# A transformer layer on eight cores: four adaLN gate units instead of three at the end of the weight stream, and their TensorE products ahead of the folds of the closing norm

## The edit

The total of units and bytes is the same. The number of adaLN units behind the MLP's last weight is four instead of three; the one more is taken from its place behind the `dn` units of chunk 5, and VectorE no longer sums it. TensorE's program does the products of the first three of the four before the folds of the closing norm, and only those of the last after them; before, it was one before and two after. At the start of the stream, units 31 and 32 now stand before `cq` 3 and `ckv` 3 and not behind them, so that set 3 (units 24 to 31) is complete in the stream before those two weights.

```diff
-LATE = 3
+LATE = 4
...
 def ada_after(kind, c):
 
-    if (kind, c) == STEPS[0] or kind == "dn" and c < 5:
-        return 2
-    return 1 if (kind, c) == ("dn", 5) else 0
+    return 2 if (kind, c) == STEPS[0] or kind == "dn" and c < 5 else 0
...
     for j in range(4):
-        fill(7 if j == 3 else 8)
+        fill(9 if j == 3 else 8)
         if j == 0:
             order.append(("rope", 0))
         order.extend((("cq", j), ("ckv", j)))
-    fill(1)
-    fill(6)
+    fill(5)
     weights("uq", 0, 6, 1)
...
-        late_gate(0)
+        for g in range(LATE - 1):
+            late_gate(g)
         pe.wait_ge(relu_done, CHUNKS)
         for h in (0, 1):
             pe.wait_ge(y_sq, 5 + h)
             op_ = M(ps[:, 0, 0:1], fold[:], stat[:, 32 + h:33 + h], start=h == 0, stop=h == 1)
         op_.then_inc(sq_fold, 1)
-        late_gate(1)
-        late_gate(2)
+        late_gate(LATE - 1)
```

## The computation

```python
def sublayer(x, c_act, w_ada, b_ada, g_pre, g_post, fn):
    shift, scale, gate = jnp.split(c_act @ w_ada + b_ada, 3, axis=-1)
    h = rmsnorm(x, g_pre) * (1 + scale[:, None, :]) + shift[:, None, :]
    return x + gate[:, None, :] * rmsnorm(fn(h), g_post)

def squared_relu_mlp(h, w_up, w_down):
    return jnp.square(jax.nn.relu(h @ w_up)) @ w_down

# D = 2048, 512 tokens, hidden 8192; c_act = silu(c)
x = sublayer(x, c_act, w_ada[0], b_ada[0], g_pre[0], g_post[0], attention)
x = sublayer(x, c_act, w_ada[1], b_ada[1], g_pre[1], g_post[1], squared_relu_mlp)
```

## Where the time went without the edit

| | |
|---|---|
| time, median of 3 runs | 847.7 us (847.07 to 849.27) |
| the profiled execution's own time | 851.6 us |
| its span on the slowest core (core 5) | 849.8 us |
| spans of the 8 cores | 839.2 to 849.8 us |
| busy: PE / DVE / ACT / POOL | 79% / 66% / 37% / 1% |
| read from HBM by that core | 280.07 MB, 330 GB/s over the span |
| chain that ended last | DMA 65%, PE 17%, DVE 9%, ACT 4% |

### Its profile

One profiled execution on the slowest core, in us unless ns is written; L12 is line 12 of the kernel. 1 busy time (PEld: TensorE's weight loads), 2 busy tenths in 40 slices (PEclk: granted clock), 3 DMA queues, 4 the chain that ended last, 5 costly groups with the idle time before them and its releaser, 6 DMA issues.

```text
span 849.8 us, 6792 instructions; the slowest of 8 cores (839.2 to 849.8 us)
## 1 busy us (share of the span) xinstructions
PE 674.1 (79%) x2528; PEld 410.8 (48%) x2528; DVE 563.5 (66%) x471; ACT 316.1 (37%) x327; POOL 5.0 (1%) x18
## 2 busy tenths in 40 slices
PE   7778986997898999695797758657787778787866
PEld 2533333377666774132464435334454545454543
DVE  3867765767486783228778776776666776666674
ACT  4241010131321210005464444535555575555653
POOL 1000000000000000000000000000000000000000
PEclk9778978898998999998789889889899999999999
DMA  9999999999999999999999999999999999999981
GB/s 282 340 346 349 330 336 349 345 320 340 344 344 331 339 345 347 334 343 342 345 337 335 347 342 342 335 343 341 344 338 340 339 343 338 337 340 342 340 307 45
DMA packets 39174, 281.04 MB, mean 331 GB/s; under 512 B 4387, under 2 KB 4515, under 8 KB 5158
## 3 DMA queue, kind: packets, MB, share of 16 engines
q1 hardware_dynamic: 38896, 279.82, 96.8%
q10 hardware_dynamic: 246, 0.79, 0.3%
HBM read 280.07 MB, written 0.52 MB: 330 GB/s over the span
## 4 chain that ended last, share of the span: by engine, by line
DMA 65%; PE 17%; DVE 9%; ACT 4%; SPq 2%; issue 1%; DVEq 0%; ACTq 0%
DMA raw<-w_ada 22%; DMA raw<-w_up 20%; DMA raw<-w_dn 20%; DVE acc L653 4%; DMA raw<-w_uk 4%; DVE split L832 3%; ACT split L518 3%; PE ps L1044 2%; SPq L332 2%; PE ps L1021 2%; PE ps L962 2%; PE ps L1057 2%; PE ps L984 1%; PE ps L1080 1%; PE ps L1133 1%
## 5 line engine op out<-in xcount | busy, mean ns | idle before, releaser
L832 DVE TENSOR_TENSOR split<-raw,split 128x2048 fp32r<-128x2048 f32 x111 | 253.8, 2291 | 123.4 <-ACT split L518 123.3
L518 ACT ACTIVATE split<-raw 128x2048 fp32r<-128x2048 f32 x111 | 211.6, 1911 | 175.0 <-DMA raw<-w_up 109.3
L653 DVE SCALAR_TENSOR_TENSOR acc<-raw,csil,acc 128x1024 f32<-128x1024 f32 x171 | 219.6, 1284 | 63.6 <-DMA raw<-w_ada 57.1
L1133 PE MATMUL ps<-split,small 128*128 128x512 f32 x256 | 105.8, 413 | 45.8 <-DVE split L832 45.6
L1133 PE MATMUL ps<-split,h_parts 128*128 128x512 f32 x192 | 90.3, 470 | 64.3 <-DVE split L832 61.3
L1134 PE MATMUL ps<-split,small 128*128 128x512 f32 x256 | 101.2, 395 | 0.0
L1133 PEld LDWEIGHTS ps<-split,h_parts 128*128 128x128 f32 x192 | 42.4, 221 | 96.6 <-issue 51.2
L1133 PEld LDWEIGHTS ps<-split,small 128*128 128x128 f32 x256 | 48.6, 190 | 74.7 <-issue 66.0
L1134 PE MATMUL ps<-split,h_parts 128*128 128x512 f32 x192 | 84.7, 441 | 0.0
L962 PE MATMUL ps<-raw,feat 128*128 128x512 f32 x128 | 64.6, 651 | 0.0
L1151 PE MATMUL ps<-raw,feat 128*64 128x512 f32 x128 | 58.4, 598 | 0.0
(11 more groups left out here) (172 smaller groups left out, 536.6 us busy)
## 6 DMA issues: line engine op xcount, KB each, us to landing
raw<-w_ada SPq DMA_DIRECT2D x95, 1024.0 KB, 31.6
raw<-w_up SPq DMA_DIRECT2D x64, 1024.0 KB, 33.9
raw<-w_dn SPq DMA_DIRECT2D x64, 1024.0 KB, 33.5
raw<-w_wo SPq DMA_DIRECT2D x16, 1024.0 KB, 28.5
raw<-w_uq SPq DMA_DIRECT2D x6, 1024.0 KB, 23.7
feat<-xt SPq DMA_DIRECT2D x4, 1024.0 KB, 11.5
raw<-w_cq SPq DMA_DIRECT2D x4, 1024.0 KB, 32.4
raw<-w_ckv SPq DMA_DIRECT2D x4, 1024.0 KB, 33.2
```

The source lines that it names most:

```text
L518: A(parts_of(x)[0], src, ACT.Copy).then_inc(hi_done, 1)
L653: op_ = V.scalar_tensor_tensor(out=to, in0=src[:, k], scalar=csil[:, 0, row:row + 1], in1=to, op0=ALU.mult, op1=ALU.add)
L832: V.tensor_tensor(low, src, high.bitcast(F32), ALU.subtract).then_inc(lo_done, 1)
L1133: M(o, st, low[:, cols], start=first, stop=False)
```

## On the chip

Run time stayed within half a per cent, down by 0.4%.

| | before | after |
|---|---|---|
| time, median of 12 runs each | 849.0 us (847.07 to 856.78) | 845.08 us (843.87 to 849.66) |
| ratio, 95% interval | | 0.996 (0.994 to 0.9979) |
| the profiled execution's own time | 851.6 us | 846.14 us |
| its span on the slowest core | 849.8 us (core 5) | 844.3 us (core 0) |
| busy: PE / DVE / ACT | 79% / 66% / 37% | 79% / 66% / 37% |

The changed kernel is faster by 0.4%, with 0.2% to 0.6% as the interval. The metric is that of the slowest core, which scatters: the runs of before spread over 9.7 us. Spans of all eight cores and stretches inside one core's timeline tell more than the two medians, and most of what follows rests on them.

A forecast was written before the change was run, and what follows sets the result against it. The stream of weights was taken to bound the kernel. The earlier weight's -3.1 us and the extra unit's +0.9 us, with 0 for the reordered start, gave -2.2 us, or 845.5 us, range 843.4 to 848.2.

The forecast's parts named there:

- the weight lands 3.1 us sooner: End of the stream: one 1 MB unit moves behind the last MLP weight, which at 342 GB/s lands 3.1 us sooner.
- the extra unit costs only what the gap before the folds doesn't hide: TensorE behind the last MLP weight: four gate units instead of three, partly hidden in the idle gap, +0.9 us.
- the reordered start of the stream counts for nothing: Start of the stream: unit 31 lands an estimated 6 us sooner, but off the path with full DMA queues, counted 0.
- The rival, TensorE held up by data or a slow clock ahead of the folds: Three gate units ahead of the folds wait; at half speed 7.4 us more, about 853 us; chance of slower 0.09.

## Looking back

### Why the prediction was right

**The main cause.** The change moves one 1 MB unit from ahead of the last MLP weight to behind it in a stream that keeps the DMA queues full, so that weight and all that hangs on it come about 3 us sooner; what is done behind it grows by only 0.71 us. With the four units and their new order at the end alone, and the start of the stream as before, the mean span of the eight cores fell by 2.5 +- 0.3 us and the time's ratio was 0.9966 (0.9946 to 0.9986). The whole change gave 845.08 against 849.0 us, ratio 0.996 (0.994 to 0.9979), and on a second chip 0.9981 (0.9961 to 1.0). One thing is argued and not shown: the unit that moved is also one that VectorE no longer sums (2.6 us of its work) in the middle of the MLP. That the gain is the stream's rests on the DMA queues, which were full there, and on its size; no run took the sum away and left the bytes in place.

**That the weight lands 3.1 us sooner** was worked out as one unit at 342 GB/s. Between the two profiled executions of the first chip, the median over the cores of the last weight's first piece on ScalarE moved from 826.6 to 823.7 us. On the second chip the landing is inferred, as the change of the mean span less that of the closing stretch (the time from the first read of the last weight's product to VectorE's scaling of the second half of the output). Four units with only their end changed gave -2.5 and +0.71 us, so -3.2; four units with one ahead of the folds -1.3 and +1.72, so -3.1; the whole change -1.6 and +0.71, so -2.3; and three units in the new order, where no unit moved, -0.9 and -1.00, so nothing. Each has a standard error of 0.3 to 0.4 us. Five units gave -2.4 us with a closing stretch 2.9 us longer on average, so -5.3 for two units, 2.7 us each. All in all one unit is worth 2.3 to 3.2 us, and the 3.1 us is in the upper part of that. The Trainium skill's page "Perfetto Trace Analysis" gives, in its section "Engine Utilization", 358 GB/s as a core's peak of HBM bandwidth. The trace agrees in kind: the windows of 10 us from 790 to 820 us show 335 to 350 GB/s on the slowest core before and after, with a DMA share of 1.00, though slices of 1.4 us reach 381.

**That the extra unit costs only what the gap before the folds doesn't hide** was right in mechanism, and its size was put a little high: +0.9 us was forecast, +0.71 us measured. The closing stretch took

| | three units | four units | five units |
|---|---|---|---|
| one ahead of the folds | 8.43 us | 10.15 us | |
| all but one ahead of the folds | 7.43 us | 9.14 us | 10.86 us |

on the cores where nothing waits for data. A unit costs 1.72 us whatever the order, and the order saves 1.00 us with three units and with four: the two effects add. The prediction put 1.85 us for a unit, half of the 3.65 us of a pair, but the last matmul's end reaches past the start of the next, so that one more unit adds less: 5.37 us for three against 3.65 for two.

**That the reordered start of the stream counts for nothing** holds within the noise. With it alone the mean span fell by 0.2 +- 0.5 us (ratio 0.9984, 0.9967 to 1.0001). The last quarter of the latent products did start sooner: on core 5 at 147.34 us and not at 151.14 in the first pair of traces. But the wait was largely exchanged: on six of the eight cores TensorE then sat 3.6 to 4.7 us for the `ckv` weight, which now stands two units later in the stream. VectorE's wait for the last unit of the set, 6.4 to 7.2 us, came back as one of 2.7 to 5.4 us for the unit behind that weight. On core 5 the DMA rate from 140 to 150 us was 347 GB/s without the change and 344 with it, with a share of 1.00 in both, so the stream itself gained nothing from the 3.8 us.

**The rival, TensorE held up by data or a slow clock ahead of the folds,** did occur, but small. In the profiled execution after the change TensorE waited for the data of the third unit in three of eight cores (0.53 us on the slowest of them), and the stretch was 0.46 to 0.93 us longer there. The clock was at its upper level, 2.4 GHz (granted clock 1.00), from 830 to 840 us on the slowest core. The wait grows with a further unit: on the second chip it struck no core in the three traces with four units, and three of eight with five, which it cost 1.15 to 1.4 us each.

**The size.** That the measured 845.08 us stands so near to the forecast 845.5 is in part luck. The forecast was counted from 847.7 us, the median of three runs; twelve runs gave 849.0, so the medians are 3.9 us apart and not 2.2. The forecast was -2.2 us or 0.25%, so that a time within 0.3% of the kernel before was called the likeliest; the first comparison showed 0.4%, on the other side of that line, though its interval reaches down to 0.2%. The surplus isn't explained by any part of the change, and it didn't come again: the whole change on a second chip was 1.6 +- 0.4 us lower in mean span. The forecast 3.1 us for the landing and the measured 0.7 us for the work behind it sum to -2.4 us, and that lies inside both intervals. The rest may be the scatter of the slowest core. One source of it can be seen. In the profiled execution before the change, TensorE on that core sat idle for 2.11 us ahead of the last weight's products and then did the first of them at the lower level of its clock, 1.2 GHz. The rows are windows of that core, core 5, and the last three numbers are the granted clock (1.00 is 2.4 GHz), the DMA share and GB/s:

```profile
832.00:834.00 2.00, 1.45 (x4) 1.20 (x5) 2.00 (x4) 0.75 (x2) 0.00 (x0) 0.66 0.06 25
834.00:836.00 2.00, 2.00 (x6) 1.53 (x5) 0.81 (x2) 0.00 (x0) 0.00 (x0) 0.50 0.06 27
```

From 836 us the clock was up again. The stretch from the weight's first piece to the first read of its product was 6.14 us there and 3.41 to 4.45 us on the other seven cores. The same dip is on one core in three of the six traces from the second chip (5.85 to 6.05 us, with the granted clock at 0.50 to 0.58 for 2 us or more). In two of these that core was the slowest, with three and with four units at the end, so it belongs to no version of the kernel.

### What to carry to other kernels

When a stream of weights bounds a kernel, what counts at its end is which bytes are the last ones: put behind the last long chain the loads that need the least work after them, and each moves that chain forward by about its own transfer time, here some 3 us for 1 MB. Fill the idle gaps of the engine that reads them, here TensorE between the last product and the folds of the norm, with those products: here 1.00 of a unit's 1.72 us was hidden so. The gain shrinks once the engine catches up with the landing data, which shows as a new DMA wait in front of those products. To judge changes of a few tenths of a per cent, measure a stretch inside each core between two fixed instructions; it repeated to 0.02 us on all cores that waited for no data and kept their clock, where the times of the slowest core scattered by several us.

### What the runs showed of the hardware

The stream doesn't end sharply. In the last 14 us of core 0 after the change the DMA rate falls in steps (the DMA view of the window 790 to 845 us, 40 slices of 1.4 us):

```profile
GB/s 381 328 328 352 369 334 328 346 352 334 346 357 369 328 352 334 334 352 346 334 346 310 381 363 334 343 292 286 319 197 83 36 27 27 6 0 110 80 191 0
```

The rate was 197, 83, 36, 27, 27 and 6 GB/s in the last slices of the stream, which fits a few of the 16 engines still having packets when the others were through. The Trainium skill's page "DMA: Bandwidth & Descriptors" says, in "Why a DMA increments its semaphore by 16 and not by 1", that a transfer runs on up to 16 engines that finish independently and has landed only with the last of them. The trace agrees: the third adaLN unit landed at 835.07 us, when most of the bandwidth had been free for some 4 us. The same kernel was 1.5% slower on the second chip (861.3 to 862.1 against 849.0 us), and the median slice of the profile's page moved 335 to 337 GB/s in the six traces from there, against 340 and 341 in the two from the first chip. That is 0.9 to 1.8% less, in line with the difference; why one chip streams slower was not tried.
